# A third block-product pair in the output projection, scatter rounds in twos and a later copy in a decoder layer

**Trace summary.** One profiled execution on the slowest core, in us unless ns is written; L12 is line 12 of the kernel. 1 busy time (PEld: TensorE's weight loads), 2 busy tenths in 40 slices (PEclk: granted clock), 3 DMA queues, 4 the chain that ended last, 5 costly groups with the idle time before them and its releaser, 6 DMA issues.

```text
span 1901.1 us, 25767 instructions
## 1 busy us (share of the span) xinstructions
PE 1895.0 (100%) x8897; PEld 1562.4 (82%) x8897; DVE 1469.0 (77%) x2147; ACT 985.1 (52%) x1207; POOL 47.2 (2%) x69
## 2 busy tenths in 40 slices
PE   9999999999999999999999999999999999999999
PEld 8888888878878888888888888888887788888887
DVE  7578775684566889889765555899988878999897
ACT  7654644444556555546454464444444455555553
POOL 0010010000000000000000000000000000000000
DMA  9986667656565669877887776777766668666664
GB/s 329 337 233 167 167 176 238 175 162 215 173 223 176 188 189 290 272 234 231 260 256 234 216 225 218 233 210 219 218 205 194 196 207 290 221 215 224 214 222 155
DMA packets 200369, 418.46 MB, mean 220 GB/s; under 512 B 46112, under 2 KB 124576, under 8 KB 199488
## 3 DMA queue, kind: packets, MB, share of 16 engines
q1 hardware_dynamic: 174048, 369.35, 62.9%
q10 hardware_dynamic: 20976, 25.19, 4.0%
q0 software_dynamic: 5232, 22.42, 3.3%
HBM read 393.03 MB, written 23.86 MB: 219 GB/s over the span
## 4 chain that ended last, share of the span: by engine, by line
PE 98%; DMA 1%; DVE 0%; issue 0%; ACT 0%; POOL 0%; SPq 0%; ACTq 0%; DVEq 0%; POOLq 0%
PE acc L688 25%; PE acc L691 25%; PE acc L695 25%; PE acc L736 2%; PE acc L738 2%; PE acc L742 2%; PE acc L1168 2%; PE side L1046 1%; PE side L1048 1%; PE side L1047 1%; PE acc L1174 1%; PE acc L1088 1%; PE acc L1087 1%; PE acc L1093 1%; PE side L861 1%; PE side L974 1%
## 5 line engine op out<-in xcount | busy, mean ns | idle before, releaser
L1641 DVE TENSOR_TENSOR w_lo<-w_raw,w_hi 128x1024 fp32r<-128x1024 f32 (+1 forms) x649 | 784.8, 1213 | 381.5 <-ACT w_hi L1215 376.7
L1215 ACT ACTIVATE w_hi<-w_raw 128x1024 fp32r<-128x1024 f32 (+1 forms) x649 | 680.7, 1052 | 701.6 <-PE acc L695 570.8
L688 PE MATMUL acc<-w_hi,xt_hi 128*128 128x512 f32 x1348 | 365.1, 393 | 0.0
L691 PE MATMUL acc<-w_hi,xt_lo 128*128 128x512 f32 x1348 | 360.7, 389 | 0.0
L695 PE MATMUL acc<-w_lo,xt_hi 128*128 128x512 f32 x1348 | 360.5, 389 | 0.0
L691 PEld LDWEIGHTS acc<-w_hi,xt_lo 128*128 128x128 f32 x1348 | 253.1, 188 | 53.2
L695 PEld LDWEIGHTS acc<-w_lo,xt_hi 128*128 128x128 f32 x1348 | 253.1, 188 | 53.0
L688 PEld LDWEIGHTS acc<-w_hi,xt_hi 128*128 128x128 f32 x1348 | 250.6, 188 | 51.9 <-issue 1.8
L688 PE MATMUL acc<-w_hi,x_hi 128*128 128x512 f32 x640 | 175.1, 395 | 0.0
L691 PE MATMUL acc<-w_hi,x_lo 128*128 128x512 f32 x640 | 171.5, 390 | 0.0
L695 PE MATMUL acc<-w_lo,x_hi 128*128 128x512 f32 x640 | 171.4, 390 | 0.0
(11 more groups left out here) (385 smaller groups left out, 2064.9 us busy)
## 6 DMA issues: line engine op xcount, KB each, us to landing
w_raw<-in_stream SPq DMA_DIRECT2D x504, 512.0 KB, 4.2
w_raw<-in_w_in SPq DMA_DIRECT2D x16, 496.0 KB, 4.0
w_raw<-in_w_in SPq DMA_DIRECT2D x16, 480.0 KB, 4.5
w_raw<-in_w_in SPq DMA_DIRECT2D x16, 464.0 KB, 3.8
w_raw<-in_w_in SPq DMA_DIRECT2D x16, 448.0 KB, 4.0
w_raw<-in_w_in SPq DMA_DIRECT2D x16, 432.0 KB, 3.8
w_raw<-in_w_in SPq DMA_DIRECT2D x16, 416.0 KB, 4.0
w_raw<-in_w_in SPq DMA_DIRECT2D x16, 400.0 KB, 3.7
```

Source lines behind the costliest of these rows:

```text
L688: pe.matmul(o[h], lhs(k0 + j, h)[0], wh[j], start=first and j == 0, stop=False)
L691: pe.matmul(o[h], lhs(k0 + j, h)[1], wh[j], start=False, stop=False)
L1215: nc.scalar.activation(w_hi[:, slot, 0:width], w_raw[:, slot, 0:width], ACT.Copy).then_inc(hi_ready, 1)
L1641: nc.vector.tensor_tensor(w_lo[:, slot, 0:width], w_raw[:, slot, 0:width], w_hi[:, slot, 0:width].bitcast(F32), ALU.subtract).then_inc(lo_ ...
```

**Starting point.**

| | us |
|---|---|
| Median of 3 runs | 1904.04 (1901.73 to 1905.06) |
| The profiled execution | 1902.91 |
| Its span, first to last instruction | 1901.1 |
| TensorE busy | 1895.0 |
| VectorE busy | 1469.0 |
| ScalarE busy | 985.1 |

**Computes.**

```python
def stick_breaking_attention(q, k, v): ...          # branch (A)
def token_mixing(xn, ...):
    ...
    merged = None
    for i, (o, wb) in enumerate(...):               # four branches
        term = sigmoid(z @ gate_up[i]) * (o @ wb)
        merged = term if merged is None else merged + term
    return merged @ w_out                           # 256 x 4096 by 4096 x 4096: the output projection
def peer_ffn(xn, wq, subkeys, u, v):
    ... top_s, experts from top-k of two key tables ...
    act = gelu(xn @ u)
    coef = gates * act[experts]
    wmat = zeros(256, 4096).at[tokens, experts].add(coef)   # the scatter
    return wmat @ v
```

**Patch.** Three edits. (1) Groups 4 and 5 (slots 328 to 359) become a third output pair with fast kp 0, 2, 4, 6, 8 and 10. The numbers of the pairs of the `v` stage and the counts of `t_used` move by one pair. The loads of x for groups 4 and 5 wait for the last fast kp of this pair, that for group 6 for its `add_pure`; the sums of this pair lie 4 KB further on; its `add_pure` steps are at kp 14, 14, 15, 15 instead of 13, 13, 14, 14. The row ends of groups 2 to 5 become 342, 350, 360, 368. (2) Scatter rounds 2m and 2m+1 are both done by TensorE after slot S+3m; `one_hots` come in slots S+3m and S+3m+1; `put_gates` and `add_gates` stay in slots S+3m+4 and S+3m+5. (3) `copy_heads("a")` goes from ScalarE's slot 189 to 191.

```diff
-OUT_PAIRS = (Pair(0, CH_OUT, FAST[4:], 0), Pair(1, CH_OUT + 2 * CPG, FAST, 2))
-V_PAIRS = (Pair(2, CH_V, FAST_LAST[5:], 8), Pair(3, CH_F, FAST_LAST, 10), Pair(4, CH_F + 2 * CPG, FAST_LAST, 17),
-           Pair(5, CH_F + 4 * CPG, FAST_LAST, 24))
-OUT_PLAIN = CH_OUT + 4 * CPG
-HEAD = {0: 2, 2: 4}
+OUT_PAIRS = (Pair(0, CH_OUT, FAST[4:], 0), Pair(1, CH_OUT + 2 * CPG, FAST, 2), Pair(2, CH_OUT + 4 * CPG, FAST, 8))
+OUT_T = 14
+V_PAIRS = (Pair(3, CH_V, FAST_LAST[5:], OUT_T), Pair(4, CH_F, FAST_LAST, 16), Pair(5, CH_F + 2 * CPG, FAST_LAST, 23),
+           Pair(6, CH_F + 4 * CPG, FAST_LAST, 30))
+OUT_PLAIN = CH_OUT + 6 * CPG
+HEAD = {0: 2, 3: 4}
...
-BLOCKED = {"c": (106, 113, 6, 1), "d": (147, 155, 8, 2), "a": (182, 189, 8, 1)}
+BLOCKED = {"c": (106, 113, 6, 1), "d": (147, 155, 8, 2), "a": (182, 191, 8, 1)}
...
-ROUND_AT = {SCATTER_AT + n * 3 // 2: n for n in range(ROUNDS)}
-PUT_END = max(ROUND_AT) + LEAD + 1
+ROUND_AT = {SCATTER_AT + 3 * m: (2 * m, 2 * m + 1) for m in range(ROUNDS // 2)}
+PUT_END = max(ROUND_AT) + LEAD + 2
...
-    out_sums = [at(f"out_sums{i}", [P, 512], F32, MG0 + (8 + 2 * i) * KB) for i in range(2)]
+    out_sums = [[at(f"out_sums{n}{i}", [P, 512], F32, MG0 + (8 + 4 * (n // 2) + 2 * i) * KB) for i in range(2)]
+                for n in range(len(OUT_PAIRS))]
...
-    OUT_OUT = {CH_OUT + (n + 1) * CPG + LEAD: n for n in range(4, GRP)}
+    OUT_OUT = {CH_OUT + (n + 1) * CPG + LEAD: n for n in range(6, GRP)}
...
-    ROW_END = {n: CH_OUT + {0: 2 * CPG, 1: 2 * CPG + 20, 2: 4 * CPG, 3: 4 * CPG + 10}.get(n, (n + 1) * CPG)
+    ROW_END = {n: CH_OUT + {0: 2 * CPG, 1: 2 * CPG + 20, 2: 4 * CPG + 14, 3: 4 * CPG + 22, 4: 6 * CPG, 5: 6 * CPG + 8}.get(n, (n + 1) * CPG)
...
-                if s in ROUND_AT:
-                    scatter(ROUND_AT[s])
+                for n in ROUND_AT.get(s, ()):
+                    scatter(n)
...
                 n, k = (q - KT // 2) // 2, 2 * (q - KT // 2)
                 act.wait_ge(row_moved, 16 * (n + 1))
+                if n >= 2:
+                    act.wait_ge(t_used, OUT_T)
...
-                if s - LEAD - 1 in ROUND_AT:
-                    put_gates(ROUND_AT[s - LEAD - 1])
+                for i in range(2):
+                    if s - LEAD - 1 - i in ROUND_AT:
+                        put_gates(ROUND_AT[s - LEAD - 1 - i][i])
...
-                if s - 1 in ROUND_AT:
-                    one_hots(ROUND_AT[s - 1])
-                if s - LEAD - 1 in ROUND_AT:
-                    add_gates(ROUND_AT[s - LEAD - 1])
+                for i in range(2):
+                    if s - i in ROUND_AT:
+                        one_hots(ROUND_AT[s - i][i])
+                    if s - LEAD - 1 - i in ROUND_AT:
+                        add_gates(ROUND_AT[s - LEAD - 1 - i][i])
...
-                if pair.fast[-1] == 12:
+                late = pair.fast[-1] == 12 or pair.order == 2
+                if late:
...
-                    pair_tasks(pair, kp, i, {0: OUT_PAIRS[1], 2: V_PAIRS[1]}.get(pair.order))
+                    pair_tasks(pair, kp, i, {0: OUT_PAIRS[1], 1: OUT_PAIRS[2], 3: V_PAIRS[1]}.get(pair.order))
...
                 pool.wait_ge(chunk_used, CH_OUT + 2 + 12 * n)
                 if n == 4:
-                    pool.wait_ge(pure_free, 2)
+                    pool.wait_ge(t_used, OUT_T)
+                if n == 6:
+                    pool.wait_ge(pure_free, 3)
```

More of the change, by code:

```diff
@@ L1053, in wait_block @@
             def wait_block(pair, i, h):
[L1055 to L1056 removed]
+                if pair.order > 3:
+                    pe.wait_ge(block_free, 4 * (pair.order - 4) + 2 * i + h + 1)
                 elif h == 0:
@@ L1098, in fast_products @@
                     pe.wait_ge(xt_lo_done, KT + kp + 1)
-                if pair.order == 2:
+                if pair.order == 3:
                     pe.wait_ge(wmat_lo, kp + 1)
-                if first and pair.order in (1, 3, 4, 5):
+                if first and pair.order in (1, 2, 4, 5, 6):
                     pe.wait_ge(pure_free, pair.order)
-                if first and pair.order == 2:
+                if first and pair.order == 3:
                     pe.wait_ge(gates_put, ROUNDS)
                 if first:
-                    pe.wait_ge(s_lo_done, 12 if pair.order >= 2 else 8)
+                    pe.wait_ge(s_lo_done, 12 if pair.order >= 3 else 8)
                 def to_c21():
@@ L2309, in t_sums @@
                     dve.wait_ge(t_lo_done, 2 * n)
-                if kp == pair.fast[0] and pair.order == 2:
+                if kp == pair.fast[0] and pair.order == 3:
                     dve.wait_ge(s_lo_done, 12)
-                if kp == pair.fast[0] and pair.order in (1, 3, 4, 5):
+                if kp == pair.fast[0] and pair.order in (1, 2, 4, 5, 6):
                     dve.wait_ge(pure_free, pair.order)
@@ L2343, in block_rows_of @@
                     return rows[:, h, n * 512:(n + 1) * 512]
-                n = 2 * (pair.order - 2) + i
+                n = 2 * (pair.order - 3) + i
                 return h_rows[:, h, n * 512:(n + 1) * 512]
             def add_pure(pair, step):
-                u, v = (t[:] for t in (out_sums if pair in OUT_PAIRS else sums))
+                u, v = (t[:] for t in (out_sums[pair.order] if pair in OUT_PAIRS else sums))
                 p1, p5, p6, p7 = (side[:, i, :] for i in range(4))
@@ L2404, in pair_tasks @@
                         t_sums(after, 0)
-                if kp in (13, 14) and pair.fast[-1] < 12:
+                if kp in (13, 14) and not late:
                     add_pure(pair, 2 * (kp - 13) + i)
@@ L2432, in _ @@
                 if pair:
-                    pair_tasks(pair, kp, i, {0: OUT_PAIRS[1], 2: V_PAIRS[1]}.get(pair.order))
+                    pair_tasks(pair, kp, i, {0: OUT_PAIRS[1], 1: OUT_PAIRS[2], 3: V_PAIRS[1]}.get(pair.order))
                 between(s)
             for pair in V_PAIRS[1:]:
-                before = V_PAIRS[pair.order - 3]
-                after = V_PAIRS[pair.order - 1] if pair.order < 5 else None
+                before = V_PAIRS[pair.order - 4]
+                after = V_PAIRS[pair.order - 2] if pair.order < 6 else None
                 for kp in range(CPG):
```

2 lines of the change are left out of this document (1 added, 1 removed).

**Outcome.** Faster: a run takes 0.51% less time than it did.

| | before | after |
|---|---|---|
| Median, us (5 runs each, same chip) | 1905.06 (1901.73 to 1905.19) | 1894.40 (1894.13 to 1894.94) |
| The profiled execution, us | 1902.91 | 1894.94 |
| Its span, us | 1901.1 | 1893.1 |

The ratio is 0.9949, 95% interval 0.9938 to 0.996: 10.66 us less by the medians, 7.97 us less by the profiled executions. The prediction (1895.0, range 1892.5 to 1899.0) held. Two things in the table are not in the prediction: the medians differ by 2.2 us more than the 8.43 of the sum, and the spread fell from 3.5 us to 0.8 us.

A forecast was written before the change was run, and what follows sets the result against it. TensorE, busy 1895.0 of 1901.1 us, was taken as the bound. Savings of 4.08, 1.95 and 2.40 us made 8.43 off 1902.91, so 1894.5, or 1895.6 for the median; 1895.0 was forecast, range 1892.5 to 1899.0.

The forecast's parts named there:

- the sum: Whole kernel: 4.08 + 1.95 + 2.40 = 8.43 us off the profiled 1902.91, giving 1894.5; 1895.6 for the median.
- Edit 1, the matmuls: Slots 328 to 359: six fast kp save 0.68 us each of TensorE's time, 4.08 us in all.
- rival E: New pair: a matmul less saves less than its pitch; at half, 2.04 us and time 1897.0; chance 0.01.
- Edit 1, the covers: New pair: VectorE's added work stays hidden behind TensorE at three thin points; cost 0, bounds 0 and 2 us.
- (a): Start of the new pair: block additions end 0.7 us before TensorE's third ring product of kp 0 needs them.
- (b): kp 2 of the new pair: the last split is ready 1.4 us before TensorE's products need it.
- (c): End of the new pair: VectorE's slots 355 to 359 take 13.7 to 15.2 us; bank freed 1.4 us early.
- Rival B: New pair: VectorE is late at its start, kp 2 or end, costing 0.5 to 2 us, about 1896.5; chance 0.12.
- Edit 2: Scatter stage: leaving narrow matmuls costs 0.12 us, paid 16 times less with rounds in twos; 1.95 us, bounds 0 and 2.0.
- Rival A: Scatter stage: rounds in twos give nothing, as each round pays its own leaving or waits; 1897.0; chance 0.12.
- Edit 3: Slot 189: moving the copy behind hi(190) and hi(191) removes TensorE's stall; 2.40 us, bounds 0 and 2.4.
- Rival C: Slot 189: the stall stays in part, from a late heads DMA or late gates; up to 2.4 us, 1897.4; chance 0.06.

The follow-up runs named there:

- e3: Kernel before with only the third fast output pair (groups 4 and 5) and its moved rows and x loads: 1899.00 us, ratio 0.9978.
- e8: Changed kernel with the first h_lo of group 1 (VectorE's slot 329) done three times over: 1896.65 us, ratio 0.9964.
- e2: Kernel before with only the scatter rounds done in twos: 1903.36 us, ratio 0.9996.
- e7: Changed kernel with put_gates and add_gates of each second scatter round one slot later: 1922.08 us, ratio 1.0098.
- e12: Changed kernel with second rounds' put_gates and add_gates one slot later, and add_gates ahead of one_hots within a slot: 1902.59 us, ratio 0.9994.
- e1: Kernel before with only copy_heads of the stick-breaking heads moved from slot 189 to 191: 1900.60 us, ratio 0.9983.
- e4: Kernel before run again without any edit: 1904.38 us, ratio 1.0004.
- e5: Changed kernel with copy_heads put back in slot 189: 1897.46 us, ratio 0.9966.
- e11: Changed kernel with copy_heads in slot 188, earlier than it ever was: 1899.68 us, ratio 0.9977.

**Why the prediction was right.**

**Edit 1, the matmuls.** 6 x 0.68 = 4.08; measured 4.08 with the other edits and 4.08 alone (e3). The pitch of a plain matmul was the right price, and rival E is out.

**Edit 1, the covers.** (a) 0.7 us to spare by count and by the trace; e8 shows that it is a limit. (b) kp 2: its last split ended at 944.85 and was wanted at 946.3, so 1.45 us for 1.4. (c) 1.6 us for 1.4, but in part by luck: I had counted seven instructions of `add_pure`, and eleven at the pair's end in place of thirteen. The nine take 6.0 us, 0.67 each; the seven at 0.68 to 0.9 had been allowed 4.8 to 6.3. VectorE needed 15.15 us for slots 355 to 359 (995.33 to 1010.48), the upper end of the 13.7 to 15.2, and started 2.5 slots ahead of TensorE, not two. VectorE is busy for 74.52 us where I said 72 to 75. The x loads were issued together at 989.20, and `add_pure`, which needs them, began at 1002.18, 13 us later. Nothing late, cost 0. Rival B did not occur.

**Edit 2.** Upper bound taken, 1.95; measured 2.02 and 2.03 (e2). The step that carried it, that the delay is one of leaving the narrow matmuls and so is paid once for two rounds, holds: 0.13 us behind sixteen, 0.12 behind eight. Rival A (nothing gained) is out. The cover was 2.4 us for 2.6, and e7 and e12 show what lies beyond it.

**Edit 3.** 2.40 by count, 2.41 in the stage, 2.45 between runs with a mean clock of 1.000 (e1). The copy ran from 549.28 to 551.18, 0.9 us later than the 548.4 to 550.3 of the count, and TensorE came to its scores at 553.50: 2.3 us to spare for 2.6. Rival C did not occur. The step on what is late next was right too: nothing, with the copy at 191 or at 190.

**The sum.** 8.43 for 8.51 by stages. Set against the runs of before with a mean clock of 1.000 (1903.05) it gives 1894.6, and 1894.40 was measured. That the profiled execution of before (1902.91) was one without a fall of the clock, and near their median, is luck: e4's trace, 1904.85 with 10.77 us in slots 188 to 190, would have shown a larger stall and another price.

**What was missing.** "The median of the runs stands 1.1 us above that execution" was taken as a plain offset that the changed kernel keeps, so 1895.6 was worked out for the median. It was no offset but a cost of the stall: in 33 of 83 runs of before the mean clock is below 1.000, and in 36 runs without the stall in none. So about 1.3 us of the median went with edit 3 on top of its 2.4, and much of the spread (5.1 us in e4, 2.1 in e1, eleven runs each), through the clock and through the varying length of the stall. In the medians first shown (1904.04 for three runs, 1905.06 for five) this effect is larger only by the luck of few runs. The range of 3.3 us in the runs of before was a hint, together with the 2.1 us for which TensorE stood idle in its trace. Over the five traces with the copy in slot 189, slots 188 to 190 vary by 2.2 us, the slots before them by 0.4 and slots 264 to 296 by 0.7. The step that failed is the 1.1 us added for the median; the sum against the profiled execution, 1894.5, was the better figure, and 1895.0 was half an offset too high.

**What to carry to other kernels.**

A wait for a DMA on an engine that works in order belongs behind whatever of the next steps is already possible; look where the next two or three instructions on its queue are needed, not where the copied data are. One stall of TensorE can cost more than its length, since the clock may fall behind it, and that can show as a spread between runs before it shows in a trace. When a cover is priced, count everything that stands ahead in the same slot: 1.4 us overlooked turned an expected 5 to 9 us into 27.7.

**What the runs showed of the hardware that I had not expected.**

- After 2.25 us in which TensorE waited, up to 552.93, the granted clock was 0.86 from 552 to 554 and 0.53 from 554 to 557 (e4), and matmuls started every 0.43 us instead of every 0.227; about 1.7 us more. The clock fell in two of the five traces with the copy in slot 189 (e4, e2; not in before, e3, e5). The distances from start to start across the stall were 2.63 and 2.38 us where it fell, 2.53, 2.03 and 2.08 where it didn't, so this length alone does not decide. In e11 two waits of 2.44 and 1.01 us went by at 1.00.
- The DMA of the heads (1024 KB) took 6.5 to 9.4 us to land over the traces. With the copy in slot 189 TensorE's stall follows its landing one for one: start to start across the stall is 2.36 or 2.37 us more than the copy's start less that of slot 188, in all five traces.
- Sixteen matmuls of 96 bf16 columns follow one another every 42 ns among fp32r ones of 227 ns, and the way from the narrow to the wide ones costs 0.12 us behind 8 and 0.13 behind 16. The mechanism of that delay was not looked into.
